# A decoder trunk on one core: the gate and up products of each pair of weight tiles, and the places of their weights

## The chip, the core and the metric

The kernel runs on one core of a Trainium2 chip. TensorE (PE) multiplies, VectorE (DVE), ScalarE (ACT) and GpSimd (POOL) work on tiles in SBUF; PE's results land in PSUM; SyncE (SP) issues the transfers of weights. The metric is device microseconds of one launch.

## The reference, cut to what matters

Two layers, each of four sub-layers: a half-step SwiGLU, a mixer (attention with a short convolution in layer 0, a gated linear recurrence in layer 1), a second half-step SwiGLU, and a gated embedding. 512 prompt tokens and 8 sample tokens go through together as 520 columns. The change touches the four SwiGLU sub-layers:

```python
def swiglu(x, wi, wo):                      # x (520, 1024), wi (1024, 2 * 2816), wo (2816, 1024)
    g, u = jnp.split(x @ wi, 2, axis=-1)
    return (jax.nn.silu(g) * u) @ wo
def ffn_half(x, g_pre, g_post, wi, wo):
    return x + 0.5 * rmsnorm(swiglu(rmsnorm(x, g_pre), wi, wo), g_post)
```

## The kernel before, in words

**Layout and precision.** Activations lie with features on the 128 partitions: x has 8 chunks of 128 features by 520 tokens, in two halves of 260. Every fp32 operand is split into a high part (rounded by ScalarE, `split`, L824) and a low part (raw minus high, VectorE, `split_low`, L1273), and a product is the sum of three: high by high, high by low, low by high. All matmuls have 260 columns.

**Weights.** A unit of weights is a region of up to 2048 columns, loaded by SP (L646). The low part overwrites the raw one, so a place is taken until PE has used it. The arena holds 6144 columns; `Plan.place` (L125) hands out places, and `Plan.blockers` finds the earlier units whose place a unit overlaps. SP issues a unit when PE has done the last job of each blocker (`acc_ready`); for block weights already when PE has used them (`sums_used`). SP, ScalarE, VectorE and GpSimd each follow a fixed order of their own. As a rule the split of unit n is done when the last job of unit n - 2 has been drained (`REFILL`, `done`); a table `early` names another job for some.

**Sub-layers.** They are numbered 0 to 7; 0, 2, 4 and 6 are SwiGLUs. 22 tiles of gated rows (j, each a gate and an up tile of 128 features) are computed in three phases, 0 to 6, 7 to 13 and 14 to 21 (`PHASES`); after each phase the rows are multiplied into the output (`part` tiles, in the last phase `out` tiles). The first 5 tiles j (sub-layers 0 and 4) or 6 (2 and 6) are plain: 16 chunk products of 3 times 2 matmuls. The others are **pairs** (66 in all): gate and up tile by both token halves are computed as a 2 by 2 block product with seven products in place of eight, for chunks 4 to 7, and plainly for chunks 0 to 3. For that GpSimd adds up weight blocks (`make_sums`, three additions, L674, L678, L680), and once per sub-layer VectorE and ScalarE form sums of activation blocks (*forms*: eight scaled chunks, `stream`; `differences`, `first_low`, `difference_lows`, `block_lows`, `last_forms`).

**One pair on PE** (`sum_pair`): four PSUM tiles in the order b, a, c, d. Seven block products of 6 matmuls (L2272): two into b (then b is ready), two into a (a is ready), two into c, one into d. Then 48 plain matmuls (L2283) into c and d, from a second unit of weights. VectorE (`sum_hidden`) goes in this order: last sum of the previous row from d (L1610), its product (L1618), b (L1640), a (L1643), the low half of the previous row (`hid_lo`, L1626), a again (L1648), the low half of the next pair's first weights (L1273), c (L1651, L1652), the low half of its second weights. ScalarE: copy from b (L978), high half of the previous row (L972), both splits of the next pair, then silu. At the end of a phase VectorE and ScalarE take the last row only behind both splits. PE's output tiles wait for `hid_lo` row by row.

## Time and profile before

| | us |
|---|---|
| median of 3 runs (2128.97 to 2131.18) | 2131.16 |
| the profiled execution | 2131.25 |
| its span | 2129.5 |
| PE busy | 2045.5 |
| DVE, ACT, POOL busy | 1385.2, 799.4, 299.6 |

The profile was taken in one execution; times in it are from the start of its span. A group has its busy time and, behind a bar, the idle time of its engine just before it and what ended it. The mean granted clock of PE is 0.986 of full speed; PE busy is modelled, since matmuls are pipelined.

### The profile page before, as it was taken

The page shows a single profiled execution, that of the slowest core. Times are in us where ns is not written, and L with a number is a line of the kernel's source. Part 1 is how long each engine was busy: PE and PEld are TensorE (multiplying, and loading weights), DVE is VectorE, ACT ScalarE, POOL GpSimd, SP SyncE. Part 2 cuts the span into 40 slices and gives each one's busy share as a digit, 9 for nine tenths or more (in the row PEclk, how much of TensorE's full clock was granted, in tenths as well). Part 3 has the DMA queues.
Part 4 walks back from the last instruction along what each step waited for, and adds up shares of the span by engine and source line. Part 5 has one row for each costly group of instructions (what it writes and reads, how often), then busy time and mean ns, then how long its engine had stood idle before and what let it go on. Part 6 is the DMA issues. An engine that isn't in the chain of part 4 may idle for free.

```text
span 2129.5 us, 38394 instructions
## 1 busy us (share of the span) xinstructions
PE 2045.5 (96%) x16696; PEld 2015.8 (95%) x16696; DVE 1385.2 (65%) x1963; ACT 799.4 (38%) x1053; POOL 299.6 (14%) x293
## 2 busy tenths in 40 slices
PE   8999899999999989899999999998998998999899
PEld 8899899999999989899999999998998998999898
DVE  6756365856768746456687656474987873746567
ACT  5423133423354413233444323232485441423243
POOL 1022040032200004032000031230000001303100
PEclk9999999999999999999999999999999999999999
DMA  4222232144422223223222222222222212323222
GB/s 162 82 88 86 87 105 100 65 155 152 157 72 80 77 77 108 87 90 116 94 80 79 92 94 95 92 85 80 87 95 80 100 68 76 106 90 100 100 90 80
DMA packets 69960, 202.83 MB, mean 95 GB/s; under 512 B 6144, under 2 KB 40224, under 8 KB 60320
## 3 DMA queue, kind: packets, MB, share of 16 engines
q1 hardware_dynamic: 64368, 183.88, 25.0%
q0 software_dynamic: 5424, 16.50, 2.4%
q8 instruction: 132, 2.16, 0.4%
q14 instruction: 36, 0.29, 0.0%
HBM read 193.78 MB, written 4.48 MB: 93 GB/s over the span
## 4 chain that ended last, share of the span: by engine, by line
PE 67%; DVE 17%; ACT 6%; DMA 6%; issue 4%; POOL 1%; DVEq 0%; ACTq 0%; SPq 0%
PE acc L2102 26%; PE acc L2283 14%; PE acc L2272 13%; PE acc L2212 9%; DMA raw<-in_weights 6%; DVE w_lo L1273 3%; ACT w_hi L824 3%; DVE t L1386 2%; PE acc L2143 1%; DVE x L1393 1%; DVE act_lo L1399 1%; DVE rs_post L1381 1%; DVE y L1554 1%; DVE form_lo L1573 1%; PE acc L2341 1%
## 5 line engine op out<-in xcount | busy, mean ns | idle before, releaser
L1273 DVE TENSOR_TENSOR w_lo<-raw,w_hi 128x1024 fp32r<-128x1024 f32 (+3 forms) x245 | 454.6, 1856 | 171.8 <-ACT w_hi L824 171.7
L824 ACT ACTIVATE w_hi<-raw 128x1024 fp32r<-128x1024 f32 (+3 forms) x245 | 373.7, 1546 | 415.7 <-DMA raw<-in_weights 273.4
L2283 PE MATMUL acc<-act_hi,w_hi 128*128 128x260 f32 x1056 | 298.6, 283 | 1.8 <-DVE act_lo L1573 1.8
L2283 PE MATMUL acc<-act_lo,w_hi 128*128 128x260 f32 x1056 | 298.2, 282 | 0.0
L2283 PE MATMUL acc<-act_hi,w_lo 128*128 128x260 f32 x1056 | 298.1, 282 | 0.0
L674 POOL TENSOR_TENSOR raw<-raw 128x512 f32<-128x512 f32 x66 | 124.4, 1884 | 1184.0 <-DMA raw<-in_weights 1184.0
L2102 PE MATMUL acc<-hid_hi,w_hi 128*128 128x260 f32 x1024 | 213.4, 290 | 48.4 <-DVE hid_lo L1626 47.0
L2102 PEld LDWEIGHTS acc<-hid_hi,w_hi 128*128 128x128 f32 x1024 | 163.2, 195 | 51.3 <-DVE hid_lo L1626 49.5
L2102 PE MATMUL acc<-hid_lo,w_hi 128*128 128x260 f32 x1024 | 211.0, 288 | 0.0
L2102 PE MATMUL acc<-hid_hi,w_lo 128*128 128x260 f32 x1024 | 210.9, 288 | 0.0
L2283 PEld LDWEIGHTS acc<-act_hi,w_hi 128*128 128x128 f32 x1056 | 199.3, 189 | 3.4 <-DVE act_lo L1573 3.2
L2283 PEld LDWEIGHTS acc<-act_lo,w_hi 128*128 128x128 f32 x1056 | 199.3, 189 | 0.0
L2283 PEld LDWEIGHTS acc<-act_hi,w_lo 128*128 128x128 f32 x1056 | 199.2, 189 | 0.0
L2102 PE MATMUL acc<-act_hi,w_hi 128*128 128x260 f32 (+1 forms) x960 | 196.6, 286 | 0.0
L2102 PE MATMUL acc<-act_hi,w_lo 128*128 128x260 f32 (+1 forms) x960 | 193.3, 283 | 0.0
L2102 PE MATMUL acc<-act_lo,w_hi 128*128 128x260 f32 (+1 forms) x960 | 193.0, 283 | 0.0
L2272 PE MATMUL acc<-form_hi,w_hi 128*128 128x260 f32 x792 | 161.2, 285 | 6.1 <-DVE form_lo L1573 3.0
L2102 PEld LDWEIGHTS acc<-hid_lo,w_hi 128*128 128x128 f32 x1024 | 163.0, 195 | 0.0
L2102 PEld LDWEIGHTS acc<-hid_hi,w_lo 128*128 128x128 f32 x1024 | 162.7, 194 | 0.0
L2272 PE MATMUL acc<-form_hi,w_lo 128*128 128x260 f32 x792 | 159.2, 282 | 0.0
L2272 PE MATMUL acc<-form_lo,w_hi 128*128 128x260 f32 x792 | 159.1, 282 | 0.0
L2102 PEld LDWEIGHTS acc<-act_hi,w_hi 128*128 128x128 f32 (+1 forms) x960 | 146.6, 187 | 2.7 <-issue 2.0
(353 smaller groups left out, 4113.0 us busy)
## 6 DMA issues: line engine op xcount, KB each, us to landing
raw<-in_weights SPq DMA_DIRECT2D x72, 1024.0 KB, 4.8
raw<-in_weights SPq DMA_DIRECT2D x136, 512.0 KB, 3.7
raw<-in_weights SPq DMA_DIRECT2D x32, 896.0 KB, 4.5
ring<-in_k_pages POOLq DMA_DIRECT2D x16, 256.0 KB, 3.7
raw<-in_weights SPq DMA_DIRECT2D x12, 256.0 KB, 5.0
x<-in_x SPq DMA_DIRECT2D x8, 260.0 KB, 6.3
out_y<-x SPq DMA_DIRECT2D x8, 260.0 KB, 2.0
ckb<-ch_rows POOLq DMA_DIRECT2D x8, 256.0 KB, 4.7
```

The lines of the kernel that those rows point to most:

```text
L674: nc.gpsimd.tensor_tensor(pairs(quad(n, 4, 2)), pairs(quad(n, 1, 2)), quad(n, 3).unsqueeze(1).broadcast_to([P, 2, QUAD]), ALU.add)\
L824: nc.scalar.activation(w_hi[n][:, at:size], raw(n, size)[:, at:size], ACT.Copy).then_inc(hi_ready, 1)
L1273: nc.vector.tensor_tensor(w_lo[n][:, at:size], raw(n, size)[:, at:size], w_hi[n][:, at:size].bitcast(F32), ALU.subtract).then_inc(lo_ready, 1)
L1381: nc.vector.reciprocal(cols(rs, half), cols(rs, half)).then_inc(rs_ready, 1)
L1386: nc.vector.scalar_tensor_tensor(out=cols(t[c % 2], half), in0=cols(y[:, c, :], half), scalar=post_gain(s, c), in1=cols(rs_post, half), op ...
L1393: nc.vector.tensor_tensor(cols(x[:, c, :], half), cols(x[:, c, :], half), cols(t[c % 2], half), ALU.add)\
L1399: nc.vector.scalar_tensor_tensor(out=cols(act_lo[:, c, :], half), in0=cols(x[:, c, :], half), scalar=pre_gain(s, c), in1=cols(act_hi[:, c, ...
L1554: ins = nc.vector.scalar_tensor_tensor(out=y[:, c, :], in0=x[:, c, :], scalar=pre_gain(s, c), in1=rs_pre[:, :], op0=ALU.mult, op1=ALU.mult)
L2102: ins = nc.tensor.matmul(a[0:width, half, 0:HALF], w[slot][:, at:at + width], m[:, half * HALF:(half + 1) * HALF], start=first and n == 0, ...
L2212: ins = nc.tensor.matmul(accs[:, n, 0:HALF], w[unit][:, at:at + P], part, start=c == 0 and k == 0, stop=c == KC - 1 and k == 2)
L2272: ins = nc.tensor.matmul(out, w[n][:, at * QUAD + i * P:at * QUAD + (i + 1) * P], m[:, i, :], start=k == 0 and i == 0, stop=stop and k == ...
L2283: ins = nc.tensor.matmul(out, w[n + 1][:, at:at + P], cols(part[:, c, :], half), start=bool(start) and c == 0 and k == 0, stop=c == 3 and ...
```

## The change

- A pair takes all eight chunks by block products: 14 of 6 matmuls, 84 in place of 90, from two units of block weights (`sums{j}.0` with chunks 0 to 3 and `sums{j}.4` with 4 to 7). PE goes through b, a, c, d with the first unit, and then again with the second; a tile is ready only after its second visit. GpSimd makes sums for both units. VectorE and ScalarE make 14 forms in place of 11, and the differences of chunks 0 to 3 as well, starting one tile earlier.
- Block units of 1792 columns, and the weights of the `part` tiles, take turns over four places: a spare one that lies over buffers unused in this time (`rs_post`, `xsum`, ...), 0, 1792 and 3584. Whole units take turns over 0, 2048 and 4096. SP waits for three finished rows before the first loads into the spare place.
- At the end of a phase the second split is done after the last row's high and low half, not before.
- At the start, two small transfers move from SP to ACT's queue, the activation table is loaded ahead of the data, and PE runs 14 small matmuls while it waits.
- In the recurrent mixer some VectorE drains change places with convolutions, scans and products.

The diff, cut:

```diff
@@ -68,10 +68,13 @@
 ARENA = 3 * UNIT
 QUAD = 2 * P
 SUMS = 7 * QUAD
-LOADS = 5
+SPARE = ARENA + UNIT
+PLACES = (SPARE, 0, SUMS, 2 * SUMS)
+LOADS = 6
 FORMS = 6
 RING = 4
 STEPS = DEC * PAGES // RING
+WARM = 14
...
-        start = -(-self.top // UNIT) * UNIT if span == UNIT else self.top
-        if start + span > ARENA:
-            start = 0
-        self.top = start + span
+        turn = self.turns[span]
+        start = turn % 3 * UNIT if span == UNIT else PLACES[turn % 4]
+        self.turns[span] += 1
...
-                pl.add_unit(f"{s}.part{ks[0]}.{m}", (*what, ks[0], ks[1] - ks[0], [col(m, 2)]))
+                pl.place(f"{s}.part{ks[0]}.{m}", [(*what, ks[0], ks[1] - ks[0], [col(m, 2)])], SUMS)
...
-                    pl.place(f"{s}.sums{j}", [(*w, 6, 2, [col(j)]), (*w, 4, 2, [col(j)]),
-                                              (*w, 6, 2, [col(FT + j)]), (*w, 4, 2, [col(FT + j)])], SUMS)
-                    pl.place(f"{s}.plain{j}", [(*w, 0, 4, [col(j), col(FT + j)])], UNIT // 2)
+                    for k in (0, 4):
+                        pl.place(f"{s}.sums{j}.{k}", [(*w, k + 2, 2, [col(j)]), (*w, k, 2, [col(j)]),
+                                                      (*w, k + 2, 2, [col(FT + j)]), (*w, k, 2, [col(FT + j)])], SUMS)
...
-                    pl.last_of_sums[f"{s}.plain{j}"] = f"{s}.d{j}"
+                    if j == FIRST_SUM(s):
+                        pl.early[pl.unit[f"{s}.sums{j}.4"]] = f"{s}.g{j - 1}"
...
-        w_hi, w_raw, w_lo = ([m[:, at:at + span] for _, _, _, at, span, _ in PLAN.loads]
-                             for m in (hi_arena, raw_arena, lo_arena))
+        place_of = lambda arena, spare: [spare[:, :] if at == SPARE else arena[:, at:at + span]
+                                         for _, _, _, at, span, _ in PLAN.loads]
...
+        (rs_post, xsum, ysum, *xsq, ysq_both, spare_hi, spare_raw, _, spare_lo) = overlay(
+            [("rs_post", [P, TOK], F32), ("xsum", [P, TOK], F32), ("ysum", [P, TOK], F32), ("xsq0", [P, TOK], F32),
+             ("xsq1", [P, TOK], F32), ("ysq", [P, 2, TOK], F32)],
+            [("spare_hi", [P, SUMS], F32R), ("spare_raw", [P, SUMS], F32)],
+            [("under_spare_lo", [P, SUMS], F32R), ("spare_lo", [P, SUMS], F32R)])
+        w_hi, w_raw, w_lo = place_of(hi_arena, spare_hi), place_of(raw_arena, spare_raw), place_of(lo_arena, spare_lo)
...
+        def form_source(i):
+
+            return (blocks(0, 0), two(form_raw[:, 1, :]), two(form_raw[:, 2, :]), two(form_raw[:, 3, :]), blocks(2, 0),
+                    blocks(2, 1), two(y[:, 0, :]), blocks(4, 0), two(y[:, 3, :]), two(y[:, 1, :]), two(y[:, 2, :]),
+                    blocks(6, 0), blocks(6, 1), two(t[0]))[i]
...
-                jobs = [last_job[m] for m in before if not is_sums(m)]
+                jobs = [last_job[m] for m in before if not is_first(m)]
                 if jobs:
                     sp.wait_ge(acc_ready, max(jobs) + 1)
-                sums = [m for m in before if is_sums(m)]
+                sums = [m for m in before if is_first(m)]
                 if sums:
-                    sp.wait_ge(sums_used, sums_count(max(sums)))
+                    sp.wait_ge(sums_used, pairs_count(max(sums)))
+                if PLAN.loads[n][3] == SPARE:
+                    s = int(PLAN.loads[n][0].split(".")[0])
+                    if n - U[f"{s}.sums{FIRST_SUM(s)}.0"] < 4:
+                        sp.wait_ge(hidl_ready, FT * (s // 2) + 3)
...
-                        make_sums(U[f"{s}.sums{j}"])
+                        for first in (0, 4):
+                            make_sums(U[f"{s}.sums{j}.{first}"])
...
+            act.dma_start(params[:, gains], params_d[:, gains]).then_inc(in_gains, 16)
+            act.dma_start(x[:, 0, :], x_d[:, 0, :]).then_inc(in_x[0], 16)
             act.wait_ge(consts_made, 3)
+            nc.scalar.activation(table_use[:, :], eps[:, :], ACT.Copy).then_inc(table_set, 1)
...
                 if j == FIRST_SUM(s) - 1:
-                    last_forms(s)
+                    high_forms(s, FORMS, 14)
...
+            def high_forms(s, first, last):
+
+                for i in range(first, last):
+                    act.wait_ge(form_made, 9 * (s // 2) + (1, 4, 2, 3, 1, 1, 5, 1, 8, 6, 7, 1, 1, 9)[i])
+                    if i == FORMS:
+                        wait_job(act, f"{s}.u{FIRST_SUM(s) - 1}")
+                    nc.scalar.activation(two(form_of(i)[0]), form_source(i), ACT.Copy).then_inc(formh_ready, 1)
...
-                n = U[f"{s}.sums{j}"] + 2
+                n = U[f"{s}.sums{j}.0"] + 2
                 split(n)
-                split(n + 1)
+                if is_sums(n):
+                    split(n + 1)
...
                     sum_hid_hi(s, b - 1)
+                    split(U[f"{s}.sums{b - 1}.4"] + 2)
...
+            def first_lows(s):
+
+                made = 9 * (s // 2)
+                low_form(s, 0)
+                dve.wait_ge(form_made, made + 4)
+                dve.wait_ge(forml_ready, form_count(s, 1))
+                nc.vector.tensor_tensor(two(y[:, 0, :]), form_source(1), blocks(2, 0), ALU.add).then_inc(form_made, 1)
+                dve.wait_ge(form_made, made + 5)
+                for i in range(1, FORMS):
+                    low_form(s, i)
...
+            def more_differences(s):
+
+                made = 9 * (s // 2)
+                n1, t3, n2 = form_source(9), form_source(10), form_source(8)
+                dve.wait_ge(forml_ready, form_count(s, FORMS))
...
-                up = gu_of(s, j)[:, 1, :]
+                d = acc_of(f"{s}.d{j}")[:, 0, 0:HALF]
                 wait_job(dve, f"{s}.d{j}")
-                wait_drained(dve, f"{s}.a{j}")
-                drains(nc.vector.tensor_tensor(two(up), tile_of(J[f"{s}.d{j}"]), two(t_both[:, TOK:2 * TOK]),
-                                               ALU.subtract), f"{s}.d{j}")
+                drains(nc.vector.tensor_tensor(cols(gu_of(s, j)[:, 1, :], 0), d, sum_halves()[2], ALU.subtract),
+                       f"{s}.d{j}")
...
-                drains(nc.vector.tensor_tensor(v, a[:, 0, :], u3, ALU.add), f"{s}.a{j}")
+                drains(nc.vector.scalar_tensor_tensor(out=cols(gu_of(s, j)[:, 1, :], 1), in0=a[:, 0, :], scalar=-1.0,
+                                                      in1=u3, op0=ALU.mult, op1=ALU.subtract), f"{s}.a{j}")
                 split_low(n)
                 wait_job(dve, f"{s}.c{j}")
                 nc.vector.tensor_tensor(cols(g, 0), c[:, 0, :], cols(g, 0), ALU.add)
                 drains(nc.vector.tensor_tensor(cols(g, 1), c[:, 1, :], u4, ALU.add), f"{s}.c{j}")
-                split_low(n + 1)
+                if is_sums(n):
+                    split_low(n + 1)
...
-                begun = FIRST_SUM(s) - 4
+                begun = FIRST_SUM(s) - 5
                 prepare = {begun: [lambda: stream(s, range(0, 4))], begun + 1: [lambda: stream(s, range(4, KC))],
-                           begun + 2: [lambda: differences(s), lambda: first_low(s)],
-                           begun + 3: []}
+                           begun + 2: [lambda: differences(s), lambda: first_lows(s)],
+                           begun + 3: [lambda: more_differences(s)]}
...
                     sum_low(s, b - 1)
+                    split_low(U[f"{s}.sums{b - 1}.4"] + 2)
...
                 last_drain(lru_v, "xr", 4)
                 conv_lo(1)
+                conv_gates(s, 2)
                 done(f"{s}.xr4")
-                conv_gates(s, 2)
...
                 scan(0)
+                scan(1)
                 last_drain(gt, "gt", 4)
                 conv_lo(7)
-                scan(1)
                 scan(2)
+                scan(3)
                 done(f"{s}.gt4")
                 gates(5)
                 last_drain(gt, "gt", 5)
-                scan(3)
                 decode_rows(0, 4)
                 gates(6)
                 for c in range(4):
...
                 decode_rows(4, 6)
-                last_drain(gt, "gt", 7)
                 mixed(4)
                 mixed(5)
+                last_drain(gt, "gt", 7)
...
+                def seventh(h, out, at, form):
 
                     if j == FIRST_SUM(s):
-                        pe.wait_ge(forml_ready, form_count(s, ready))
-                    hi, lo = (two(m) for m in form_of(form))
+                        pe.wait_ge(forml_ready, form_count(s, 7 * h + form + 1))
+                    hi, lo = (two(m) for m in form_of(7 * h + form))
                     for k, (w, m) in enumerate(((w_hi, hi), (w_hi, lo), (w_lo, hi))):
                         for i in range(2):
-                            ins = nc.tensor.matmul(out, w[n][:, at * QUAD + i * P:at * QUAD + (i + 1) * P], m[:, i, :],
-                                                   start=k == 0 and i == 0, stop=stop and k == 2 and i == 1)
+                            ins = nc.tensor.matmul(out, w[n + h][:, at * QUAD + i * P:at * QUAD + (i + 1) * P], m[:, i, :],
+                                                   start=h == 0 and k == 0 and i == 0, stop=h == 1 and k == 2 and i == 1)
                     return ins
...
+                seventh(0, b[:, 0, 0:HALF], 1, 0)
+                seventh(0, b[:, 1, 0:HALF], 6, 1)
                 a = claim(J[f"{s}.a{j}"])
+                seventh(0, a[:, 0, 0:HALF], 5, 2)
+                seventh(0, a[:, 1, 0:HALF], 4, 3)
                 c = claim(J[f"{s}.c{j}"])
+                seventh(0, c[:, 0, 0:HALF], 0, 4)
+                seventh(0, c[:, 1, 0:HALF], 3, 5)
                 d = claim(J[f"{s}.d{j}"])
+                seventh(0, d[:, 0, 0:HALF], 2, 6).then_inc(sums_used, 1)
                 wait_unit(n + 1)
+                seventh(1, b[:, 0, 0:HALF], 1, 0)
+                seventh(1, b[:, 1, 0:HALF], 6, 1).then_inc(acc_ready, 1)
+                seventh(1, a[:, 0, 0:HALF], 5, 2)
+                seventh(1, a[:, 1, 0:HALF], 4, 3).then_inc(acc_ready, 1)
+                seventh(1, c[:, 0, 0:HALF], 0, 4)
+                seventh(1, c[:, 1, 0:HALF], 3, 5).then_inc(acc_ready, 1)
+                seventh(1, d[:, 0, 0:HALF], 2, 6).then_inc(acc_ready, 1)
...
+            for _ in range(WARM):
+                nc.tensor.matmul(acc[ACCS - 1][:, 1, 0:P], mean_of[:, :], mean_of[:, :], start=True, stop=True)
...
```

## Rows read from the trace of the kernel before

**Rows 1.** Page, part 1: busy us (share of the span) xinstructions, by engine.

```profile
PE 2045.5 (96%) x16696; PEld 2015.8 (95%) x16696; DVE 1385.2 (65%) x1963; ACT 799.4 (38%) x1053; POOL 299.6 (14%) x293
```

**Rows 2.** PE waits of the span: engine, line, releaser, total us, times, longest.

```profile
PE acc L2102 <- DVE hid_lo L1626: 47.0, 12, 7.0
```

**Rows 3.** Chain of waits, end of a phase: start us, us, what, count.

```profile
860.96 5.02 PE acc L2272 x42
865.98 5.74 PE acc L2283 x48
...
871.74 4.55 DMA raw<-in_weights
...
876.31 1.70 ACT w_hi L824
...
882.94 2.10 PE acc L2102 x8
```

**Rows 4.** VectorE in time, one pair: start us, us, line, operation, [idle before].

```profile
830.63 0.43 DVE L1640 TENSOR_TENSOR t<-acc,gu 128x260 f32<-128x260 f32 x1 [0.32 <-ACT gu L978]
831.64 0.70 DVE L1643 TENSOR_TENSOR t<-acc,t 128x520 f32<-128x520 f32 x1 [0.58 <-PE acc L2272]
832.25 0.69 DVE L1626 TENSOR_TENSOR hid_lo<-gu,hid_hi 128x520 fp32r<-128x520 f32 x1
832.86 0.42 DVE L1648 TENSOR_TENSOR t<-acc,t 128x260 f32<-128x260 f32 x1
833.20 2.02 DVE L1273 TENSOR_TENSOR w_lo<-raw,w_hi 128x1792 fp32r<-128x1792 f32 x1
```

**Rows 5.** VectorE groups by form: count, total us, mean ns, idle before.

```profile
L1651 DVE TENSOR_TENSOR gu<-acc,gu 128x260 f32<-128x260 f32 x66 | 28.1, 426 | 48.8 <-PE acc L2283 48.8
```

**Rows 6.** ScalarE in order of time, the same pair.

```profile
830.21 0.39 ACT L978 ACTIVATE gu<-acc 128x260 f32<-128x260 f32 x1 [2.87 <-PE acc L2272]
...
831.02 2.64 ACT L824 ACTIVATE w_hi<-raw 128x1792 fp32r<-128x1792 f32 x2
```

**Rows 7.** GpSimd in order of time, two stretches.

```profile
837.68 2.01 POOL L674 TENSOR_TENSOR raw<-raw 128x512 f32<-128x512 f32 x1 [6.77 <-DMA raw<-in_weights]
839.76 0.74 POOL L678 TENSOR_TENSOR raw<-raw 128x256 f32<-128x256 f32 x1
...
1380.35 1.30 POOL L674 TENSOR_TENSOR raw<-raw 128x512 f32<-128x512 f32 x1 [1.54 <-DMA raw<-in_weights]
```

**Rows 8.** VectorE in order of time, where it met GpSimd.

```profile
1380.64 2.89 DVE L1273 TENSOR_TENSOR w_lo<-raw,w_hi 128x1792 fp32r<-128x1792 f32 x1 [4.26 <-ACT w_hi L824]
```

**Rows 9.** PE in order of time, rows that begin after a wait.

```profile
75.32 0.48 PE L2272 MATMUL acc<-act_hi,w_hi 128*128 128x260 f32 x2 [2.08 <-DVE act_lo L1573]
...
733.88 0.51 PE L2272 MATMUL acc<-form_hi,w_hi 128*128 128x260 f32 x2 [0.97 <-DVE form_lo L1573]
...
747.27 0.51 PE L2102 MATMUL acc<-hid_hi,w_hi 128*128 128x260 f32 x2 [0.71 <-DVE w_lo L1273]
...
757.82 0.80 PE L2102 MATMUL acc<-hid_hi,w_hi 128*128 128x260 f32 x2 [5.96 <-DVE hid_lo L1626]
...
1629.52 0.75 PE L2341 MATMUL acc<-act_hi,w_hi 128*128 128x260 f32 x4 [2.23 <-ACT act_hi L1160]
...
1641.93 0.50 PE L2212 MATMUL acc<-xc_hi,w_hi 128*128 128x260 f32 x2 [2.09 <-DVE w_lo L1270]
...
2019.56 0.80 PE L2102 MATMUL acc<-hid_hi,w_hi 128*128 128x260 f32 x2 [6.93 <-DVE hid_lo L1626]
```

**Rows 10.** Two stretches: us, busy of five engines, granted clock (PEclk), DMA share, GB/s.

```profile
75.90:79.10 3.20, 3.20 (x16) 3.02 (x15) 2.86 (x5) 0.30 (x1) 0.00 (x0) 0.50 0.39 116
882.90:888.10 5.20, 5.16 (x24) 5.17 (x25) 0.70 (x1) 0.77 (x1) 0.00 (x0) 0.50 0.01 3
```

**Rows 11.** Start of the kernel: ScalarE, then PE.

```profile
4.33 1.28 ACT L829 ACT_TABLE_LOAD   x1 [4.33 <-DMA raw<-in_weights]
...
24.02 1.04 PE L2247 MATMUL acc<-xsum,mean_of 128*128 128x260 f32 x4
```

128 lines of the change are left out of this document (41 added, 87 removed).

## The prediction

> **What bounds the kernel now.** I read the page's first part, then PE's own waits, then the chain of waits over one phase, then VectorE, ScalarE and GpSimd in order of time over one pair. PE is busy 96% of the span [rows 1], so only its work and its few waits matter. The largest wait, 47.0 us in 12 pieces, is for the low half of the last gated row at the end of a phase [rows 2]. The chain shows how: the last pair ends, a weight transfer issued only then takes 4.55 us, ScalarE rounds it in 1.70 us, VectorE subtracts, and only behind that come the row's own operations; PE stands until 882.94, and its next 8 products take 2.10 us where 0.95 would be normal: half the clock [rows 3]. Inside a phase PE never waits: a pair is 42 block products (5.02 us) and 48 plain ones (5.74), so 0.1195 us each and 10.75 us a pair [rows 3]. The others have slack there: with the pair that starts at 828.56 (860.96 less three pairs is 828.71, which the chain counts from the last result of the pair before, 0.15 after the first matmul), VectorE begins the low half of the next pair's block weights at 833.20 and is done at 835.22 [rows 4], 4.1 us before PE wants them.
>
> **The change part by part.** The sum is made against the profiled execution, 2131.25 us (span 2129.5); the median of the runs is 2131.16, the same.
>
> 1. Products. A pair has 84 in place of 90: 6 x 0.1195 = 0.72 us. There are 66 pairs [rows 5], so 47.3 us, if PE stays the bound.
>
> 2. What the new order does to the splits. This is the step that decides. Before, the tiles b and a are complete after 12 and 24 products, since they hold only chunks 4 to 7. Now they hold all eight chunks, and the second four come in PE's second round: b is complete after 42 + 12 = 54 and a after 66 products. VectorE's order is not changed: it waits for a, then adds, then the low half of the previous row, then the next addition, and only then the low half of the next pair's first weights, for which PE waits. Times from the pair's first matmul: before, a was seen at 831.64 - 828.56 = 3.08, that is 24 x 0.1195 + 0.21. Now it is 66 x 0.1195 + 0.21 = 8.10. From there to the start of the low half is 833.20 - 831.64 = 1.56 [rows 4] (the third addition has become a scalar_tensor_tensor from PSUM of 260 columns; I take the same time). 9.66 + 2.02 + 0.05 to PE = 11.73 us. PE's own products are done at 10.03. So a pair takes 11.73, not 10.03, and 0.98 more than before. ScalarE is no tighter: b at 6.66, copy and the row's high half (831.02 - 830.21 = 0.81) and 1.70 us of rounding [rows 3, 6] end at 9.2, before VectorE wants it.
>
> 3. GpSimd. It now makes sums for both halves, two sets of three additions a pair. A set starts 837.68 - 828.56 = 9.12 us after a pair's start, 3.9 after the first half has released its place [rows 7]. That is as before, but there VectorE was on its way into PSUM operations, and now it is the moment at which VectorE ends the row's low half (8.71 to 9.40) and goes on to the critical one at 9.66. One place of the trace shows such a meeting: GpSimd's first addition at 1380.35 (1.30 us) [rows 7], VectorE's low half nominally at 1380.64, taking 2.89 in place of 2.02 and ending 1.88 after GpSimd [rows 8]. And GpSimd at 837.68 took 2.01 in place of 1.30: it waited for VectorE. So: GpSimd enters at 9.40, takes 1.14, VectorE ends at 10.54 + 1.88 = 12.42, and the pair takes 12.47 us. Bounds: 11.73 (it comes late or does not block) and 12.47. I take 12.47, since the landing time is steady, for the pairs that have two more pairs behind them in the phase; for the last two 11.73; for a phase's first pair, which has no previous row, the meeting is within 0.1 us (11.23 or 12.34), 11.8.
> The Trainium skill, SBUF — State Buffer, section Who interferes with whom (and SBUF: two separate sides), calls the two engines' shared port pair an exclusive lock which the first to start holds for its whole instruction, against VectorE operations with two SBUF inputs. By that rule the pair takes 12.47; if the two merely shared bandwidth it would end between 11.73 and that. The 1380.64 row agrees with the lock [rows 8].
>
> Phase 2 (7 pairs): 11.8 + 4 x 12.47 + 2 x 11.73 = 85.1 against 75.3, +9.9. Phase 3 (8 pairs; its last split is a unit of 2048, +0.27): 97.9 against 86.0, +11.9. Four sub-layers of each: +87. Without the lock +56.
>
> 4. The row ahead of the split. After the last pair the chain is now 0.43 + 0.70 + 0.64 + 0.70 and hand-overs from VectorE's free moment: 12.6 + 3.2 = 15 to 16 us after the pair's start, and PE, which starts the output tiles at 11.73, wants the row after 36 products, at 16.0. The waits go: phases 2 and 3 had 32.5 us of the 47.0, four of 6.8 to 7.0 (the last at 2019.56) and four of 1.1 to 1.4 [rows 2, 9]; phase 1's are in step 5. So do four half-clock stretches behind the long ones; from 882.94 to 888.1 the clock stands at 0.50 [rows 10], 5.2 us at half speed or 2.6 lost: four times, -10.5. The late second split (to about 18) is in time for 21.7.
>
> 5. Places. Block units take turns over four places, whole units over three. Counting turns: sub-layer 0 starts its pairs at the spare place; sub-layers 2 and 4 start at 1792 to 3584, which the last two whole units (0 to 2048, 2048 to 4096) both overlap; in 6 the second half's place overlaps the last whole unit. A transfer that before went ahead by two units now waits for the last plain tile to end. In 2: 3.9 (release to GpSimd) + 2.9 (1.30 + two times 0.74 and gaps) + 1.7 + 2.0 = PE starts 10.6 us late. ScalarE and VectorE stand in their order too, so the previous row, the second four differences, the last gate tile, the second split and form 6 come one after another: 21.8, where PE wanted form 6 at 14.9. With the late row behind it the output tiles start 31.6 us after the last plain tile; before it was 747.27 - 732.9 = 14.4, then 5.96 of waiting [rows 9] and 2 of clock. +9, and +2 for the clock behind the long wait. Sub-layer 4, two pairs: +19. Sub-layer 6: the wait is in the second half only, +1.5. Sub-layer 0 loses its first waits (the longer is 2.08 at 75.32 [rows 9]) and gains the new ones at the pairs: -2.5, within -5 and 0. Sum +29; bounds +5 (transfers earlier than I count) and +45.
> Phase 3 of sub-layers 4 and 6 ends at 1792 to 5376, and the first output unit sits at 4096 and 2048: its transfer waits for the last pair. 10.2 + 4.6 [rows 3] + 1.9 + 2.3 (1.70 and 2.02 by 2048/1792) = PE starts at 19.0, not 12.0: 2 x 7 = +14, and +5 of clock.
>
> 6. Forms: 22 VectorE operations in place of 15, 0.61 each, in tiles where VectorE has 4 us to spare a unit: nothing, or up to +3 a sub-layer (in the sum for 2, 4, 6 already).
>
> 7. Start. The table load (1.28 us at 4.33) is taken off ScalarE's way, and 14 small matmuls run ahead of the first, whose stretch was at half rate. The sum tile stood at 24.02 [rows 11] and needs VectorE's last square, then at 23.5; both come 1.3 to 1.8 earlier. -1.8; bounds -3.5 and 0. The two transfers that SP no longer issues now go out on ScalarE's queue before its first rounding, which waits for its weights until 4.33 anyway.
>
> 8. The recurrent mixer's order: PE has waits of 2.23 and 2.09 us there [rows 9]; drains later and scans earlier could cut or lengthen them. -2, between -6 and +4.
>
> Small waits at the first pairs of phases 2 and 3, some 1.9 us together, are covered by the new ones: -1.9. Sum: 29 + 87 - 32.5 - 10.5 + 19 - 1.9 - 1.8 - 2 = +86.3, so 2131.25 + 86.3 = 2217.6.
>
> **The rivals.**
> - No meeting with GpSimd: the pair takes 11.73. For it: only 0.3 us part the two, and elsewhere GpSimd waits instead [rows 7]. 2218 - 31 = 2187. Chance 0.24.
> - The clock falls inside the phases. PE then waits 2.4 us in each contended pair. The wait of 2.08 was followed by a stretch at 0.50 from 75.9 [rows 9, 10]; one case doesn't say how often it happens. If half of the 36 contended pairs lose 1.7 us (a stretch of 3.4 at half speed), it is +31: 2249. Against it: the waits are single, with 10 us of work between. Chance 0.20.
> - The places cost little, since transfers are released earlier than I count: -49 of step 5 but the phases stay: 2169. Chance 0.06.
> - The other side: the split of the next pair is not held by a. The one place is the VectorE low half at 9.66; if it lies before a, a pair is 10.03 us. From a pair of 10.75 on it gains, that is if the low half is done a microsecond sooner than I have it. Then -47 in step 1 in place of +87 (of which phase 1's share, 4, is in step 5): 2218 - 87 - 43 = 2088. For it: ScalarE's and VectorE's busy shares are low. Against it: their order is fixed in the code and a is needed in it. Chance 0.08.
>
> **How the numbers follow.** The likeliest, 2218, has 0.42, its own range 2198 to 2238 by steps 5, 7 and 8. The range for 8 in 10 reaches from 2155 (no lock, cheap places) to 2265 (the clock case with dear places). What this kernel's measurement can tell from no change is about 0.2%, 4 us. Faster is the last rival and a little of errors I do not see: 0.09; within 0.2%: 0.02; slower 0.89.
>
> **What would show it.** The chain or the PE list should show VectorE's w_lo as PE's largest wait, some 50 pieces of 1.5 to 2.5 us, at the start of each pair; the distance from pair to pair 11.7 and 12.5 us; VectorE's low halves of 1792 with a second group of 2.7 us or more; hid_lo no longer a wait; PE standing 10 us at the first pairs of sub-layers 2 and 4 and 7 at the end of 4 and 6; the sum tile near 22.3 us. The prediction is wrong if pairs follow each other within 10.75 us, or if the first blocks of sub-layers 2 and 4 land before the last plain tile ends.

## The result

The kernel after takes 2274.64 us (median of four runs, 2267.56 to 2283.63), the kernel before 2131.17 beside it: a ratio of 1.068 [1.063, 1.073]. The forecast was 2218, the top of its range 2265. The profiled execution took 2267.56 us (span 2265.9), 136.3 more than that of before where the steps had summed to +86.3; the explanation is made against it. Two of the four runs took 2268 us at a mean granted clock of 0.963, the other two 2281 and 2284 at 0.959, so that differences between medians carry some 7 us that differences between profiled spans don't.

The page's first part, and its row of TensorE's granted clock over 40 slices (answers to [rows 1]):

```profile
PE 2056.4 (91%) x16328; PEld 2019.1 (89%) x16328; DVE 1458.0 (64%) x1991; ACT 841.1 (37%) x1066; POOL 599.3 (26%) x491
PEclk9899999999999899989999899999999989999999
```

PE has 368 records fewer and is busy 11 us longer: some of its products ran at half clock. The mean clock is 0.963 (before 0.986): 167 us of the span stood at 0.50, half of full speed (before 58). The expectations below count 169, with what stands behind the last instruction.

PE's waits (engine, line, releaser: total us, times, longest), where before the largest was hid_lo [rows 2]:

```profile
PE acc L2289 <- DVE w_lo L1285: 77.2, 29, 10.8
PE acc L2289 <- DVE spare_lo L1285: 58.6, 29, 2.9
PE acc L2120 <- DVE w_lo L1285: 28.8, 8, 9.1
PE acc L2289 <- DVE act_lo L1587: 11.8, 4, 3.8
PE acc L2289 <- DVE gu L1535: 11.6, 4, 4.3
PE acc L2120 <- DVE spare_lo L1285: 6.9, 4, 2.3
```

The wait for hid_lo is gone. In its place are 58 waits for the low half of a pair's first block weights (L2289 is `sum_pair`, L2120 the output tiles), 12 at the first output tiles, and two kinds of four that the prediction did not have: for a low form (act_lo) and for the drain of a plain tile (gu).

The chain of waits over three pairs of phase 2 in sub-layer 2 (start us, us, what, count):

```profile
866.36 0.69 DVE hid_lo L1644
867.05 0.34 DVE gu L1666
867.39 2.70 DVE w_lo L1285
870.09 0.04 issue
870.13 9.74 PE acc L2289 x66
...
881.55 2.71 DVE spare_lo L1285
884.26 0.04 issue
884.30 8.21 PE acc L2289 x66
```

The chain runs as step 2 drew it: 66 products, the sum from a, the row's low half, a again, the low half of the next weights. The first pair takes 14.17 us and the second 12.66 (from 870.13 to 884.30, and on to 896.96), and all that parts them is the same 66 products in 9.74 and in 8.21 us. The windows of phase 3 of sub-layer 2, before and after (stretch, its us, busy us of PE, PEld, DVE, ACT and POOL with counts, granted clock, DMA share, GB/s):

```profile
921.30:1007.55 86.25, 86.25 (x722) 86.06 (x721) 58.41 (x78) 32.03 (x38) 28.15 (x21) 1.00 0.33 110
```

```profile
962.60:1069.70 107.10, 90.19 (x675) 88.54 (x673) 65.42 (x77) 35.31 (x37) 60.15 (x39) 0.92 0.24 76
```

Before, PE never stands there and the clock is 1.00; after, it stands 17 us and the clock averages 0.92.

Each stretch of pairs is taken from the last product ahead of it, so that a wait ahead of its first pair is in it, to PE's first output product. The two traces then differ as follows (us, summed over the four sub-layers; in brackets what of it stood at half clock; where PE waits in such a stretch nothing is lost by it):

```
                                        before          after      change   forecast
first pairs (phase 1)                   83.4 (3)      143.0 (65)   +59.6
output tiles behind them               180.2 (14)     162.7 (3)    -17.5    together +29
phase 2, 7 pairs each                  303.7 (0)      358.0 (34)   +54.3    +39.6
output tiles behind it                 183.4 (20)     161.2 (0)    -22.2
phase 3, 8 pairs each, to output       347.5 (0)      430.5 (50)   +83.0    +59.7
outputs, mixers, start and end        1031.4 (21)    1010.5 (15)   -20.9    these two -41.8
```

### The profile page after: what moved, and what is told of

The parts are those of the page before. It is cut to its first block, busy times and chain, and to the rows that moved or that the text cites. A ratio compares the mean times of both kernels' runs of the same rounds, so it can differ in the third digit from the quotient of the medians.

```text
span 2265.9 us, 37860 instructions
## 1 busy us (share of the span) xinstructions
PE 2056.4 (91%) x16328; PEld 2019.1 (89%) x16328; DVE 1458.0 (64%) x1991; ACT 841.1 (37%) x1066; POOL 599.3 (26%) x491
## 4 chain that ended last, share of the span: by engine, by line
PE 65%; DVE 26%; ACT 4%; issue 4%; DMA 2%; POOL 0%; DVEq 0%; ACTq 0%; POOLq 0%
PE acc L2120 29%; PE acc L2289 24%; PE acc L2230 8%; DVE w_lo L1285 6%; DVE spare_lo L1285 3%; DVE hid_lo L1644 2%; DMA raw<-in_weights 2%; DVE t L1398 2%; DVE x L1405 1%; DVE act_lo L1411 1%; ACT w_hi L841 1%; DVE gu L1666 1%; DVE rs_post L1393 1%; DVE act_lo L1587 1%; PE acc L2351 1%
## 5 line engine op out<-in xcount | busy, mean ns | idle before, releaser
L1285 DVE TENSOR_TENSOR w_lo<-raw,w_hi 128x1792 fp32r<-128x1792 f32 (+3 forms) x204 | 436.6, 2140 | 103.7 <-ACT w_hi L841 103.6
L841 ACT ACTIVATE w_hi<-raw 128x1792 fp32r<-128x1792 f32 (+3 forms) x204 | 347.6, 1721 | 207.5 <-POOL raw L696 132.8
L2289 PE MATMUL acc<-act_hi,w_hi 128*128 128x260 f32 x990 | 201.9, 285 | 6.5 <-DVE act_lo L1587 6.5
L2289 PE MATMUL acc<-act_hi,w_lo 128*128 128x260 f32 x990 | 200.9, 285 | 0.0
L2289 PE MATMUL acc<-act_lo,w_hi 128*128 128x260 f32 x990 | 200.7, 285 | 0.0
L2120 PE MATMUL acc<-act_hi,w_hi 128*128 128x260 f32 (+1 forms) x960 | 196.6, 286 | 0.0
L2120 PE MATMUL acc<-act_hi,w_lo 128*128 128x260 f32 (+1 forms) x960 | 193.4, 283 | 0.0
L2120 PE MATMUL acc<-act_lo,w_hi 128*128 128x260 f32 (+1 forms) x960 | 193.0, 283 | 0.0
L2120 PE MATMUL acc<-hid_hi,w_hi 128*128 128x260 f32 x800 | 165.4, 289 | 28.8 <-DVE w_lo L1285 28.8
L2289 PE MATMUL acc<-form_hi,w_hi 128*128 128x260 f32 x396 | 94.5, 325 | 80.9 <-DVE w_lo L1285 77.2
L2120 PE MATMUL acc<-hid_lo,w_hi 128*128 128x260 f32 x800 | 163.2, 286 | 0.0
L2120 PE MATMUL acc<-hid_hi,w_lo 128*128 128x260 f32 x800 | 163.1, 286 | 0.0
L2289 PEld LDWEIGHTS acc<-act_hi,w_hi 128*128 128x128 f32 x990 | 154.7, 191 | 6.9 <-DVE gu L1535 6.9
L2289 PEld LDWEIGHTS acc<-act_lo,w_hi 128*128 128x128 f32 x990 | 154.7, 191 | 0.0
L2289 PEld LDWEIGHTS acc<-act_hi,w_lo 128*128 128x128 f32 x990 | 154.1, 190 | 0.0
L2120 PEld LDWEIGHTS acc<-hid_hi,w_hi 128*128 128x128 f32 x800 | 125.8, 192 | 30.4 <-DVE w_lo L1285 30.4
L2289 PE MATMUL acc<-form_hi,spare_hi 128*128 128x260 f32 x396 | 90.3, 312 | 66.5 <-DVE spare_lo L1285 58.6
L2289 PEld LDWEIGHTS acc<-form_hi,w_hi 128*128 128x128 f32 x396 | 72.5, 224 | 87.3 <-DVE w_lo L1285 83.2
L690 POOL TENSOR_TENSOR spare_raw<-spare_raw 128x512 f32<-128x512 f32 x33 | 52.0, 1575 | 369.5 <-DMA spare_raw<-in_weights 369.5
```

Source lines behind the costliest of these rows:

```text
L690: nc.gpsimd.tensor_tensor(pairs(quad(n, 4, 2)), pairs(quad(n, 1, 2)), quad(n, 3).unsqueeze(1).broadcast_to([P, 2, QUAD]), ALU.add)\
L841: nc.scalar.activation(w_hi[n][:, at:size], raw(n, size)[:, at:size], ACT.Copy).then_inc(hi_ready, 1)
L1285: nc.vector.tensor_tensor(w_lo[n][:, at:size], raw(n, size)[:, at:size], w_hi[n][:, at:size].bitcast(F32), ALU.subtract).then_inc(lo_ready, 1)
L2120: ins = nc.tensor.matmul(a[0:width, half, 0:HALF], w[slot][:, at:at + width], m[:, half * HALF:(half + 1) * HALF], start=first and n == 0, ...
L2289: ins = nc.tensor.matmul(out, w[n + h][:, at * QUAD + i * P:at * QUAD + (i + 1) * P], m[:, i, :], start=h == 0 and k == 0 and i == 0, stop ...
```

## The experiments

All ratios are to the kernel before, run beside each. Where nothing else is said, an edit is to the kernel after.

**1. The next pair's split ahead of tiles b and a (a_order).** The lines are moved up; where they stood before, they are taken out.

```diff
 # ScalarE, sum_hidden
+                n = U[f"{s}.sums{j}.0"] + 2
+                if is_sums(n):
+                    split(n)
+                if previous:
+                    sum_hid_hi(s, j - 1)
                 wait_job(act, f"{s}.b{j}")
 ...
 # VectorE, sum_hidden
                     sum_product(s, j - 1)
+                if is_sums(n):
+                    split_low(n)
+                if previous:
+                    sum_low(s, j - 1)
                 dve.wait_ge(one_copied, pairs_count(n - 2))
```

> The kernel after with one edit: in a pair, the high and low half of the next pair's first block weights stand on ScalarE and VectorE ahead of whatever waits for tiles b and a (for a phase's last pair the order stays). Theory 1 (the wait for tile a holds the low half, and that is what a pair costs): the PE waits of 1.68 and 2.44 us at the pair starts go, a pair takes 10.0 to 10.4 us in place of 11.7 to 14.2, and with the waits the half-clock stretches inside phases 2 and 3 go too. Phases 2 and 3 together take 786 us in the profile after; seven and eight pairs of 10.04 and 5 us at each end of 4 and 6 are some 620 to 645. The time is 2100 to 2125. Theory 2 (GpSimd's additions and VectorE's total work bound the pair, whatever the order): a pair stays at 11.2 us or more, the time is above 2180. The places' cost (first pairs of sub-layers 2 and 4, ends of 4 and 6) stays in either.

Measured: 2114.23 us, 0.992 [0.990, 0.993]: 160 us faster than the kernel after. Its chain inside phase 3 of sub-layer 2 is PE alone:

```profile
911.92 28.70 PE acc L2295 x237
...
940.65 30.73 PE acc L2295 x252
```

Phases 2 and 3 take 289.7 and 348.3 us and nothing in them but the ends of phase 3 (10 us) is at half clock. A pair takes 10.3 us, so theory 1 holds: the wait for a was what a pair cost. The first pairs and the ends of sub-layers 4 and 6 cost what they did.

**2. GpSimd's sums behind the low half (a_late).**

```diff
                 wait_raw(pool, n)
+                if is_sums(n - 2):
+                    pool.wait_ge(lo_ready, n - 1)
```

> The kernel after with one wait added: GpSimd begins the sums of a block unit only when the low half of two units earlier is done (0.4 to 3 us later than now, with time to spare before they are needed). Theory (the meeting with GpSimd prolongs the critical low half from 2.02 to 2.77 us in pairs with two more behind them): all gaps at pair starts are 1.68 us, some 36 pairs gain 0.75, 27 us, and with shorter waits some of the half-clock stretches go, so 2215 to 2245. If the 2.77 us come from elsewhere (a transfer, the address): gaps stay 2.44 and the time within 5 us of the kernel after.

Measured: 2203.25 us, 1.034 [1.033, 1.036], 71 faster than after and better than expected. The chain in phase 3 of sub-layer 2:

```profile
956.34 8.21 PE acc L2291 x66
...
965.88 0.34 DVE gu L1668
966.22 1.94 DVE w_lo L1287
968.16 0.04 issue
968.20 8.23 PE acc L2291 x66
```

The low half takes 1.94 in place of 2.7, and a pair 11.9 us. The meeting with GpSimd is the cause of the 0.75 us; it now falls on the second low half of the pair (2.73 us at 968.73), for which PE does not wait. But 36 times 0.75 is 27 us; the rest is the clock: with waits of 1.7 us, still one in each pair, not one stretch inside phases 2 and 3 is at half clock but for the ends of 4 and 6, and the mean is 0.979. (The waits of 1.7 and 2.4 us are counted from the end of a pair's products as PE takes them in; PE's list counts from the modelled end of the last, 0.16 later, and has 1.5 and 2.3.)

**3. PE kept busy through the wait (a_fill).**

```diff
+                b = claim(J[f"{s}.b{j}"])
+                if j not in (FIRST_SUM(s), PHASES[1][0], PHASES[2][0]):
+                    for _ in range(FILL):                       # FILL = 6
+                        nc.tensor.matmul(b[:, 0, 384:512], mean_of[:, :], mean_of[:, :], start=True, stop=True)
                 wait_unit(n)
-                b = claim(J[f"{s}.b{j}"])
```

> The kernel after with 6 matmuls of 128 fp32 columns ahead of PE's wait at each pair that is not the first of a phase, into columns of b's bank that nothing reads. They delay nothing as long as they take less than the 1.68 or 2.44 us that PE stands there. Theory 1 (the idle time itself brings the clock down in the phases): the half-clock stretches inside phases 2 and 3 (76 us at half clock in the stages ph2 and ph3 of the profile after, 84 with those of phase 1 beyond the first pairs) mostly go, the gaps stay as long as they are: 30 to 45 us faster, some 2225 to 2240. Theory 2 (the clock falls for another reason, such as the total load): the half-clock total stays near 169 us and the time within 5 us of the kernel after, or above it by the fillers that outlast the wait.

Measured: 2230.16 us, 1.047 [1.045, 1.048], 44 faster than after. The low halves still take up to 3.0 us and the chain still ends there, but the products do not slow down:

```profile
961.49 3.00 DVE spare_lo L1286
...
964.53 8.21 PE acc L2290 x66
```

The windows of phase 3 of sub-layer 2 in the four kernels (after is above with 0.92): the kernels with the late sums, the fillers and the early split.

```profile
944.90:1039.70 94.80, 82.85 (x676) 81.21 (x674) 65.11 (x77) 35.31 (x37) 47.71 (x39) 1.00 0.28 85
```

```profile
952.10:1052.00 99.90, 92.16 (x759) 90.62 (x757) 65.64 (x77) 35.31 (x37) 59.95 (x39) 1.00 0.27 81
```

```profile
905.50:988.80 83.30, 81.93 (x676) 80.97 (x674) 72.22 (x77) 35.54 (x36) 52.99 (x39) 1.00 0.32 96
```

So the clock in the phases was PE's own idleness. The span fell by 36.3 us, phases 2 and 3 together from 788.5 to 754.9, and the time at half clock from 167 to 90, in the two phases from 84 to 13, which lies in the long waits at the ends of 4 and 6.

**4. The kernel before with the row ahead of the split alone (b_row).**

```diff
                 split(n)
-                split(n + 1)
+                if is_sums(n):
+                    split(n + 1)
 ...
                     sum_hid_hi(s, b - 1)
+                    split(U[f"{s}.plain{b - 1}"] + 2)
 # and the same on VectorE with split_low, behind sum_low
```

> The kernel before with one part of the change alone: for a phase's last pair the row's own high and low half stand ahead of the second split. Theory (step 4 of the prediction): the 47.0 us of waits for hid_lo and the half-clock stretches right behind them go; 47 + 8 times 2.6 less what the late split then costs: 2070 to 2080. Rival (the second split then comes late, and the wait only changes its name): within 10 us of before.

Measured: 2066.41 us, 0.970 [0.969, 0.972], 4 us below the expected range. The span falls by 64.8: of the 47.0 us of waits [rows 2] nothing is left, and the clock's mean goes from 0.986 to 0.998. The late second split is hidden. This one part, six lines, is a version that beats both kernels.

**5. The places laid out anew, first try (a_places; with the early split: a_both).**

```diff
+        pl.turns[UNIT] += (FIRST_SUM(s) * 2 - pl.turns[UNIT]) % 3      # ahead of the plain units
+        pl.turns[SUMS] += -pl.turns[SUMS] % 4
         for a, b in PHASES:
+            if b == FT:
+                pl.turns[SUMS] += (2 - pl.turns[SUMS]) % 4             # ahead of phase 3
 ...
+        pl.turns[UNIT] += (2 - pl.turns[UNIT]) % 3                     # ahead of the output units
```

> The kernel after with the turns of the places set anew at three points of each sub-layer (ahead of its plain units, ahead of phase 3, ahead of the output units), so that no block place of a first pair and no first output unit overlaps the unit still in use. The order inside pairs stays. Theory (step 5): the gaps of 11 us at the first pairs of sub-layers 2 and 4, those of 3 to 4 behind them and the 9.3 us at the ends of phase 3 of 4 and 6 go, with the half-clock stretches behind them (17.1 and 23.9 us in phase 1 of 2 and 4): phase 1 together from 141.8 to some 95 us, the two ends 15 us, 2205 to 2220. Rival (the new first pairs are held by ScalarE's and VectorE's order, not by the transfers): phase 1 stays above 125 us, and the time above 2240.

> Both edits on the kernel after: next pair's block split ahead of tiles b and a, and the places set anew. If the two costs are independent: 2114 less 45 to 70 for the places and the clock behind them, 2045 to 2070; it beats the kernel before, and the product of fewer operations is then seen (a pair 10.28 us as in the kernel with the order alone, in place of 10.75). If the early split only moves the wait to the places: near 2100.

Measured: 2270.07 us, 1.063 [1.059, 1.067], and 2114.80, 0.993 [0.991, 0.994]: no gain in either, against both expectations. The first pairs did fall, from 143.0 to 117.1 us and from 141.6 to 120.0, but each turn that is skipped can put a unit where one of the two before it lies, and the loss came back elsewhere: in the first kernel phase 3 grew by 8 us, and the table's last row by 21 in the first and 20 in the second. PE's waits in the second kernel show new ones at the mixers and their outputs, where there were none of this size:

```profile
PE acc L2241 <- DVE w_lo L1293: 12.6, 2, 9.2
...
PE acc L2131 <- DVE sig L1543: 5.6, 1, 5.6
```

**6. The clock at the first pairs (a_warm).** On the kernel with the early split.

```diff
+                keep(46 if s in (2, 4) else 6, b)      # matmuls of 128 columns nobody reads, first pair only
                 wait_unit(n)
 ...
+                keep(2 if s == 2 else 16, a)
 ...
+                keep(16 if s in (2, 6) else 11, c)
 ...
+                if s >= 4:                             # and 38 ahead of the output's first unit
```

> The kernel with the early split (2114 us, half-clock total 91.1 us, of which 64.9 in phase 1 and 10.0 at the ends of phase 3 of 4 and 6), with small matmuls of 0.22 us each, whose results nothing reads, in front of PE's waits at each sub-layer's first pair (46 in sub-layers 2 and 4 ahead of the first block unit, 6 in 0 and 6; then 2 to 16 ahead of tiles a and c) and 38 at the ends of phase 3 of sub-layers 4 and 6. None changes what PE waits for. Theory (step 5's surplus is the clock behind these waits, not longer waits): the half-clock total falls below 30 us, and the time by 20 to 35 us to 2080 to 2095. Rival (these stretches come from the work around them, or the waits shift by what the fillers take): half-clock total above 65 us, time within 8 us of 2114.

Measured: 2112.60 us, 0.991 [0.989, 0.993]. Half the theory holds: the time at half clock fell from 89 to 17 us. But the time did not move, where 20 to 35 us less were expected. Phase 1 of sub-layer 2, without and with the fillers:

```profile
720.10:752.60 32.50, 15.14 (x88) 14.25 (x86) 19.48 (x25) 11.30 (x15) 7.04 (x6) 0.74 0.36 127
```

```profile
723.20:755.80 32.60, 25.38 (x216) 24.60 (x214) 19.47 (x25) 11.28 (x15) 7.07 (x6) 1.00 0.40 145
```

At a clock of 0.74 or 1.00 it lasts 32.5 us: PE isn't what it waits for. So the 65 us at half clock in phase 1 cost next to nothing, and what costs there is the chain of the other engines. For the kernel after this is the chain over the same stretch, with pieces left out:

```profile
761.06 3.82 DMA raw<-in_weights
...
767.98 1.71 ACT w_hi L841
...
773.71 0.70 DVE hid_lo L1561
774.41 0.61 DVE y L1606
...
776.27 0.71 DVE t L1612
777.01 0.71 DVE gu L1535
...
778.28 1.69 ACT w_hi L841
780.00 2.03 DVE w_lo L1285
782.03 0.61 DVE gu L1535
782.64 1.62 DVE act_lo L1587 x3
784.38 3.13 DVE act_lo L1587 x5
...
791.21 1.94 DVE spare_lo L1285
793.20 6.87 PE acc L2120 x55
```

From 761.06, where the last plain tile ends and the transfer may start, to the first output product at 793.20 are 32.1 us; step 5 had counted 31.6 along the same chain.

**7. Forms earlier, then places without collisions (a_forms, a_full).** Both on the kernel with the early split.

```diff
-                           begun + 2: [lambda: differences(s), lambda: first_lows(s)],
-                           begun + 3: [lambda: more_differences(s)]}
+                           begun + 2: [lambda: differences(s), lambda: first_lows(s), lambda: more_differences(s)],
+                           begun + 3: []}
 # a_full also
+                    if j == FIRST_SUM(s):
+                        pl.turns[SUMS] = 0
+                        pl.places = [SPARE] + {0: [2 * SUMS, 0, SUMS], UNIT: [0, 2 * SUMS, SUMS],
+                                               2 * UNIT: [0, SUMS, 2 * SUMS]}[pl.loads[-1][3]]
 ...
+                pl.turns[SUMS] += s % 4 == 2 and m == 2 and ks[0] > 0
 ...
+        pl.turns[UNIT] = max(range(3), key=lambda t: (pl.distance(t), -((t - pl.turns[UNIT]) % 3)))
```

> The kernel with the early split (2114 us), and VectorE makes the second four chunks' differences (4 operations) one plain tile earlier, ahead of the last plain tile's multiplication instead of between it and that tile's drains. Theory (step 6 was wrong: at a sub-layer's first pair PE waits for VectorE, which stands in its order: differences, drain of the last plain tile, 8 low forms; the kernel after has 4 waits of 11.6 us in all on that drain and 4 of 11.8 us on a low form): the drain's waits shrink to under 4 us in all, the form's by some microseconds, 8 to 16 us faster, 2098 to 2106. Rival (ScalarE's eight high forms or the transfers set it): within 4 us of 2114.

> The same, and the places laid out anew so that no unit overlaps one of the two before it anywhere: the order of the three places of the arena is chosen for each sub-layer by where the last plain unit stands, one turn is left out in the second output tiles of sub-layers 2 and 6, and the output units begin where nothing near overlaps. Theory (step 5's cost is the overlap alone, and the first try at it lost elsewhere what it gained by units that overlapped the one just before): the 10.95-us gaps at sub-layers 2 and 4 and the 9.3-us ones at the ends of 4 and 6 go and no new gap of over 3 us appears: 35 to 50 us below the kernel with the forms alone, 2055 to 2070. Rival (as in the first try, the waits move): within 10 us of the kernel with the forms alone.

Measured: a_forms 2110.15 us, 0.991 [0.990, 0.993]; a_full 2077.14, 0.975 [0.974, 0.977]. The waits for gu are gone (12.2 us before), but two of 10.9 us in all for spare_lo came, and phase 1 fell only from 141.6 to 134.6, 4 us in the time, less than expected: the first pairs of sub-layers 2, 4 and 6 became 2.7, 3.7 and 1.0 us shorter, those of sub-layer 0 not at all (37.5 against 37.0), and the output tiles behind them 4 us longer in sum. Theory and rival share this one, and it stays open which of the two orders held what. The places are worth 33 us, a little under what was expected: no gap of 9 or 11 us is left, phase 3 falls from 347.8 to 332.4 and phase 1 to 121.4.

**8. Block products from phase 2 on (a_later).** On a_full.

```diff
-FIRST_SUM = lambda s: 6 if s % 4 else 5
+FIRST_SUM = lambda s: PHASES[0][1]
 ...
                 act.wait_ge(h_ready, FT * (s // 2) + j + 1)
                 nc.scalar.activation(hid_hi[:, row_of(j), :], up, ACT.Copy).then_inc(hidh_ready, 1)
+                if j == FIRST_SUM(s) - 1:
+                    high_forms(s, FORMS, 14)      # and last_forms on VectorE, behind the last plain row
```

> The kernel with early split, forms moved and places laid out anew (2077 us), and all rows of phase 1 are plain: pairs by block products begin only with phase 2, and VectorE and ScalarE make the 8 last forms while PE does the first output tiles. The six pairs of phase 1 took 121.4 us there; as plain rows they have 96 products of 0.1195 us, 11.5 us each, 69 us. Theory (what is left of the surplus in phase 1 is that the forms of the second four chunks are made where PE waits for them, not the block products themselves): 45 to 52 us less, with 2 to 4 us of waiting per sub-layer for the last plain row, so 2030 to 2045, below the kernel before with the row ahead of the split (2066). Rival (the first pair of phase 2 now has these waits, or the output tiles get late weights because VectorE makes forms): 2060 or more.

Measured: 2034.27 us, 0.955 [0.954, 0.957], the fastest of all. Its largest waits on PE:

```profile
PE acc L2144 <- DVE w_lo L1302: 9.4, 8, 1.3
PE acc L2144 <- DVE hid_lo L1576: 7.9, 4, 3.0
```

Six rows go back from 84 to 96 products, 8.6 us of PE, and still the time is 43 us shorter: the forms of the second four chunks are made while PE has output tiles to do. The edit moves the forms and takes the pairs out of phase 1 at once, so it does not say which of the two cost what. PE is busy 98% of the span at a clock of 0.997. The fewer products are seen at last: 60 pairs with six products less are 43 us by step 1's price, and this kernel stands 32 us below that of experiment 4.

**9. Start and recurrent order alone (b_best).** The kernel of experiment 4 with the 14 matmuls, the table load, the two transfers on ScalarE's queue and the recurrent mixer's order.

> The kernel before with the row ahead of the split (2066 us by itself), and with the parts of steps 7 and 8: 14 small matmuls ahead of the first, the table load and two transfers on ScalarE's queue at the start, and the recurrent mixer's new order on VectorE. Theory: the parts are worth what the stage table shows of the kernel after (start 68.6 to 67.2 us, the recurrent stretch 0 to 3 us): 2062 to 2066. Rival: they are worth nothing by themselves, 2066 to 2068.

Measured: 2067.29 us, 0.970 [0.968, 0.971], the same as 2066.41. Before the first pair it stands at 67.2 in place of 68.3 us, and no more than that comes of steps 7 and 8. It has one wait of 2.4 us in phase 2 of sub-layer 2 and two short stretches at half clock that experiment 4 has not, which take it back.

## Why the prediction was wrong

**The mechanism of the waits was right, and its price came out nearly as worked.** Steps 2 and 3: the low half waits for a, VectorE meets GpSimd, pairs of 11.73 and 12.47 us forecast, 11.9 (experiment 2) and 12.66 measured. Most of the 0.19 is a reading: step 3 lets GpSimd's addition take 1.14 us, where its own row has 1.30 [rows 7]. Two rows of the trace of after, from one pair, show the meeting (VectorE's low half, GpSimd's second addition):

```profile
1000.33 2.77 DVE L1285 TENSOR_TENSOR spare_lo<-spare_raw,spare_hi 128x1792 fp32r<-128x1792 f32 x1
...
1001.30 2.39 POOL L694 TENSOR_TENSOR raw<-raw 128x256 f32<-128x256 f32 x1
```

GpSimd's first addition runs from 999.92 for 1.30 us, VectorE's low half ends 1.88 after that, as the forecast had it from [rows 8], and then GpSimd pays too, 2.39 in place of 0.74. Experiment 2, which takes the meeting away from this low half, has 2.02 in place of 2.77. The exclusive lock of the Trainium skill (SBUF — State Buffer, Who interferes with whom) agrees with these rows. Without the half clock phases 2 and 3 grew by some 104 us (137.3 less the 34 worked out below), forecast 99.

**The step that failed: no clock behind the new waits.** Step 4 priced half-clock stretches behind old long waits, and step 5 behind new ones, but the 2.4-us waits of steps 2 and 3 carried none; that the clock falls inside the phases was a rival, with 0.20 and 31 us. It is what happened. Phases 2 and 3 have 34 and 50 us at 0.50; 9 of them lie in the long waits at the ends of 4 and 6, the other 75 are 22 stretches of 3.4 us at work. 66 products take 9.74 us with such a stretch in them and 8.21 without, so 22 times 1.53 or 34 us were lost (an estimate from these rows). Experiment 3 is the proof, since it leaves the waits for VectorE as they were and adds only matmuls that nobody reads: the two phases became 33.6 us shorter. The ground for ranking it low was that the waits are single with 10 us of work between, and that there was one case. The trace of before has three single waits of this size [rows 9], and the clock fell behind two of them: behind 75.32, as the prediction says, and behind the 2.09 us at 1641.93, but not behind the 2.23 us at 1629.52:

```profile
1629.50:1633.00 3.50, 3.48 (x29) 3.48 (x30) 3.43 (x3) 0.73 (x2) 0.56 (x1) 1.00 0.05 15
1642.60:1645.90 3.30, 3.30 (x17) 3.30 (x16) 1.88 (x4) 0.64 (x1) 0.00 (x0) 0.50 0.00 0
```

Two of three is more than the half that the rival took, and it was given 0.20. Its own size was near: half of the 36 contended pairs at 1.7 us each, 31, where it was 22 stretches at 1.53.

**A second term: the first pairs, +42 in place of +29.** By sub-layer, output tiles behind them included: 0: +9.4 (forecast -2.5), 2: +8.9 (+11), 4: +21.7 (+19), 6: +2.1 (+1.5). Steps 5 and 6 hold in three of four; the miss, 11.9 of the 13, is sub-layer 0, which has no clash of places, so that step 6's "nothing" is bare there: VectorE's four differences stand ahead of the drain of the last plain tile, and PE waits 4.3 us for the drain and 2.7 for the low form. In order of time, kernel after:

```profile
70.67 0.69 DVE L1606 TENSOR_TENSOR y<-y 128x520 f32<-128x520 f32 x1
71.28 1.78 DVE L1607 TENSOR_TENSOR y<-y 128x520 f32<-128x520 f32 x1
72.98 1.22 DVE L1609 SCALAR_TENSOR_TENSOR y<-y 128x520 f32<-128x520 f32 x1
74.23 1.10 DVE L1612 TENSOR_TENSOR t<-y 128x520 f32<-128x520 f32 x1
75.36 0.70 DVE L1535 TENSOR_TENSOR gu<-acc,rs_pre 128x520 f32<-128x520 f32 x1
```

But it is not the place of these four alone. Experiment 7 moves them ahead of that tile's own work, the wait for the drain goes, and the first pairs of sub-layer 0 are no shorter, since now the first block weights' low half is late:

```profile
PE acc L2296 <- DVE spare_lo L1288: 6.8, 1, 6.8
```

In the kernel after, the chain of waits runs there through VectorE and ScalarE alone from 59.7 us to 91.5, and whatever is moved within it is paid for at another place of it. So VectorE's 4 us to spare a unit did not cover this stretch. Which part of that chain costs the 12 us was not tested; experiment 8, which takes forms and pairs out of phase 1 together, gives 43 us over all four sub-layers, and experiment 6 shows that the half clock, which looks the worst of the whole trace here, costs nothing.

Step 5 also read one time wrongly: 732.9 is not the end of the last plain tile of sub-layer 2 but of the first block products; PE began those at 732.03, so the stretch before was 15.2 us and not 14.4, which makes its +9 a +8.

**Step 4** was right in size: forecast -43 by itself; with steps 7 and 8 and the 5 us of clock at the ends -41.8, measured -43.1; alone on the kernel before, -64.8, since there all 12 waits go. **Step 5's ends of phase 3**: 9.1 us of waiting each, against 1.8 in sub-layers 0 and 2, so 7.3 longer; forecast 7: right. **Steps 7 and 8**: forecast -3.8; the sum tile came at 23.54 (before 24.02, forecast 22.3), the first pair 0.4 us earlier here and 1.1 in experiment 9, and the recurrent order was within what can't be told from nothing. **Step 1**: six products fewer were worth nothing here since PE was not the bound, and became worth their time only with the order, the places and the forms put right. The rival "the split of the next pair is not held by a", 2088, is experiment 1: 2114 with the first pairs' surplus of 13 in it and a pair of 10.3 in place of 10.03.

In sum: +86.3 forecast, +34 for the clock in the phases, +4 for the pairs' waits, +13 for the first pairs, -1 for the rest: +136.

## What to carry to other kernels

- When a change lengthens what one engine must see before it may start the next thing, look at the fixed order of the others first: here 47 us fewer of PE's work turned into 143 us more, by operations that were free in themselves and stood in the wrong place, and one move in that order gave back 160.
- A wait on TensorE costs its own time and the clock behind it; price both wherever PE is the bound, also for waits that are short and frequent. Where PE isn't the bound, the clock is free (experiment 6: 32.5 us at 0.74 and at 1.00): a low clock in a row is no cost until the chain runs through PE.
- Spare time of an engine over a unit is no slack where the chain already runs through that engine; moving an operation within the chain only renames the wait (experiment 7, sub-layer 0).
- Take a change apart before it is kept or dropped: one of its parts alone was worth 3%, and hidden under the other.

## What the runs showed of the hardware

- By PE's list of waits (0.16 us under the 1.7 and 2.4 of the text): in phases 2 and 3 of the kernel after, 34 waits of 2.3 to 2.9 us were followed by 20 stretches of 3.4 us at half clock, and first waits of 1.9 and 2.0 us by two more; waits of 1.5 us at the pairs of experiment 2 brought none in these phases (the two long ends excepted). In the trace of before, two of three single waits of 2.1 to 2.2 us were followed by a stretch at 0.50. Six matmuls of 0.22 us that nobody reads, put into these waits, held the clock at 1.00 there, with 36 us less in the span.
- A stretch of 3.4 us at 0.50 cost 1.53 us where PE worked (66 products in 9.74 in place of 8.21 us), and nothing where it waited.
- Two engines that meet at SBUF both pay: VectorE's low half takes 2.77 in place of 2.02, GpSimd's additions 2.39 and 2.53 in place of 0.74. A wait that put GpSimd behind was worth some 27 us by itself and, with the clock, 63.5 in the profiled span (71 in the medians).
